# One transformer block chain on one core: the router rewritten, and in the experts' loop the second product moved behind the next chunk's first product

## Chip, cores and metric

One core of a Trainium2 chip runs the kernel. The metric is the device time of one execution in microseconds, lower is better; times are medians over several runs. The chip's profiler recorded one execution of the kernel before, and all rows below come from that record.

## What is computed

A batch of 256 tokens with 1024 features passes two layers of a first block (attention, layer norms, a squared-ReLU MLP) and then one layer of a second block. That layer modulates the tokens, mixes them (retention and latent attention side by side), and ends with a mixture of experts. Only this last part is touched:

```python
u = modulate(rmsnorm(h, norm2), sh2, sc2)             # u = rmsnorm(h) * (1 + sc2) + sh2
h = h + g2 * hier_moe(u, ...)
# hier_moe: 4 groups of 8 experts; the best group by t @ w_grp + b_grp,
# in it the best two experts by t @ w_exp + b_exp, gates from their softmax
hid = silu(t @ w1[e]) * (t @ w3[e])                   # 1024 -> 256, twice
out = out + (hid * gate[:, e]) @ w2[e]                # 256 -> 1024
return rmsnorm(h, final_norm)
```

The router so decides which of the 32 experts each token uses; every expert's weights are 3 MB of 32-bit numbers.

## The kernel before

The kernel is written engine by engine, with an order fixed by hand and counting semaphores between the engines. Everything that comes before the router streams weights through a ring of four 1 MB slots: SP issues the load of block b when block b−4 has been split (`lo_ready`), ScalarE and VectorE split each half into a high and a low part, and TensorE forms three products for one.

**Router.** The last product of the mixer (B_WO) ends by tile of 128 tokens (`tile_ready`). VectorE adds it to the residual and scales the row (`residual`, L2387), ScalarE makes the squares and the root, TensorE turns the tile (`turn_rows`, L1210) and forms the logits (L1221). The shift of the modulation is added later: TensorE turns it into columns with one-column products (`shift_columns`, L1228), multiplies it with the router's weights (L1237) and spreads that row (L1243), VectorE adds it when it takes the logits (L2415), and ScalarE adds it as a bias of four small copies when it takes a gathered half (`take_gathered`, L1782). VectorE finds the best experts up to `mask_ready` (L2452). TensorE then forms the positions (L1255 to L1259), which stand behind eight products that put the residual into the output banks (L1251). VectorE writes the selection matrix, TensorE gathers the chunk's tokens with it (L1266), ScalarE copies them to `xe`.

**Experts' loop.** Experts are taken in quads (four experts side by side in TensorE's columns), a quad's tokens in chunks of 32 per expert. How many chunks a quad has is known only after routing; the loop runs over all chunks, in order of quads. For each chunk TensorE does, in this order: `up(0)` with w1 (L1300), `up(1)` with w3 (L1302), half of the gather for the next chunk, `combine` of the chunk before into the output banks (L1282), turning of the hidden rows and gates, the other half of the gather, and the second product with w2 (L1326, called `down` after the change). VectorE and ScalarE make `hid`, the turned copy, and after the second product y, its rounded part and the rest.

**Loads of the experts.** w3 and w2 of a quad have one set of four slots each; w1 has two, and GpSimd copies the second into the first (L584). SP issues all loads in this order:

```python
for s in range(1, QUADS):                                # L471 to L482
    done = sp.value_load(tabs[0:1, s - 1:s], ...)        # chunks up to the end of quad s-1
    sp.wait_ge(S["w3_used"], done);  load_w3(s, 0..3)
    sp.wait_ge(S["w2_used"], done);  load_w2(s, 0..3)
    sp.wait_ge(S["w1_moved"], 4 * s + 1);  load_w1(s + 1, 0..3)
```

`w3_used` is signalled after `up(1)`, `w2_used` after the second product, `w1_used` after `up(0)`; GpSimd copies w1 of quad s once it has landed and the last chunk of quad s−1 has signalled `w1_used`, and `up(0)` waits for `w1_moved` of all four copies. The tiles in the trace: w1 lies in exp_ring; w3 in stage, mod and twice big; w2 in big, v_tm, mod and, as the last of the four, o_tm. Every one of these loads has line L438.

Of the kernel before, what the change touches and what calls it, by code (L numbers as in the profile page):

```python
# [8 lines left out]
D = 1024  # L9
KT = D // 128  # L10
# [104 lines left out]
def program(nc, A):  # L115
# [3 lines left out]
    with ctx:  # L119
# [124 lines left out]
        lg_shift = carve(1, 36)  # L244
# [46 lines left out]
        def sem(name):  # L291
# [14 lines left out]
            r_stat r_rstd rows_ready r_row0 r_out res_ready m_ready sq2_done u_done cols_mm cols_done crow_mm crow_done lg_ready lg_copied lg_max lg_exp lg_m2 lg_e2 mask_ready pos_ready trips_ready  # L306
# [48 lines left out]
        def _(sp):  # L355
# [68 lines left out]
            for b, w, c in ((B_RV, w_in, 2048), (B_RG, w_in, 3072), (B_GR, w_in, 4800), (B_GM, w_in, 5824),  # L424
                            (B_RO, A["w_ret_o_2"][0, :, :], 0), (B_MO, A["w_mla_o_2"][0, :, :], 0)):
                for i in range(4):
                    half, k = divmod(i, 2)
                    load(b + i, w[512 * k:512 * k + 512, cols(c + 512 * half, 512)].rearrange("(k p) n -> p k n", p=128))
            for i in range(4):
                load(B_WO + i, w_row_tiles(A["w_out_2"][0, :, :], 2 * i, cols(0, D)))  # L430

# [17 lines left out]
            sp.wait_ge(S["st_ready"], 4)  # L449
            load_w3(0, 0)  # L450
            sp.wait_ge(S["xh_ready"], 20)
            load_w3(0, 1)
            sp.wait_ge(S["yret_ready"], QT)
            load_w3(0, 2)
            sp.wait_ge(S["mla_merged"], 2 * QT)
            load_w3(0, 3)
# [10 lines left out]
            sp.wait_ge(S["cols_done"], 2)  # L467
# [120 lines left out]
        def _(pe):  # L588
# [604 lines left out]
            for q in range(QT):  # L1193
                for i in range(2, 4):
                    for k in range(2):
                        half_ready(B_WO + i, k)
                        for half in range(2):
                            last = out_part(i, k, half, q)
                        if q == 1:
                            last.then_inc(S["half_used"], 1)  # L1200
                if q == 0:
                    last.then_inc(S["tile_ready"], 1)
# [5 lines left out]
            def turn_rows(q):  # L1208

                pe.wait_ge(S["m_ready"], q + 1)  # L1210
                tile_to_feature_major(o_tm, q)
                return groups[0]

            def logits(q, turned_at, between=lambda: None):

                for kt in range(KT):
                    if kt % 4 == 0:
                        emptied(turned_at - 2 + kt // 4)
                    if kt == 4:
                        between()  # L1220
                    last = pe.matmul(pp[:, q, 0:36], q_t[:, kt, q * 128:(q + 1) * 128], w_rt[:, kt, :],  # L1221
                                     start=(kt == 0), stop=(kt == KT - 1))
                return last

            def shift_columns(out, shift):

                for k in range(KT):
                    last = pe.matmul(out[:, k:k + 1], shift[:, k, :], con("ones", 1)[:, 0:1], start=True, stop=True)  # L1228
                last.then_inc(S["cols_mm"], 1)
# [5 lines left out]
            pe.wait_ge(S["cols_done"], 1)  # L1235
            for k in range(KT):
                pe.matmul(acc[0:1, 1, 0:36], modc[:, 0, k:k + 1], w_rt[:, k, :], start=(k == 0), stop=False)  # L1237
            pe.matmul(acc[0:1, 1, 0:36], con("ones", 1)[:, 0:1], brow[0:1, 0:36], start=False, stop=True)\
                .then_inc(S["crow_mm"], 1)

            def every_row():
                pe.wait_ge(S["crow_done"], 1)
                pe.matmul(pp[:, 0, 64:100], con("ones", 1), brow[0:1, 0:36], start=True, stop=True)\  # L1243
                    .then_inc(S["crow_mm"], 1)
# [4 lines left out]
            for q in range(QT):  # L1249
# [20 lines left out]
            busy(1, tp[:, 0, :])  # L1270
            pe.wait_ge(S["cols_done"], 2)
# [23 lines left out]
            with pe.Fori(0, chunks) as i:  # L1295
                quad = pe.value_load(tabs[0:1, bass.ds(i + 8, 1)], min_val=0, max_val=QUADS - 1)
                pe.wait_ge(S["w1_full"], 64)
                pe.wait_ge(S["w1_moved"], quad * 4 + 1)
                pe.wait_ge(S["xe_done"], i * 2 + 2)
                up(0, lambda e, cols: w1_slots[:, e, cols]).then_inc(S["w1_used"], 1)  # L1300
                pe.wait_ge(S["w3_full"], quad * 64 + 64)
                up(1, lambda e, cols: w3_slots[e][:, cols]).then_inc(S["w3_used"], 1)  # L1302

                pe.wait_ge(S["sel_ready"], i + 2)
                pe.wait_ge(S["y0_low"], i + 1)
                gather(0)
                combine(0)
                pe.wait_ge(S["y1_low"], i + 1)
                combine(1)

                pe.wait_ge(S["gsel_ready"], i + 1)
                pe.wait_ge(S["hid_done"], i + 1)
# [5 lines left out]
                gather(1)  # L1318

                pe.wait_ge(S["w2_full"], quad * 64 + 64)  # L1320
                pe.wait_ge(S["turned_done"], i + 2)
                for half in range(2):
                    pe.wait_ge(S["xe_done"], i * 2 + 3 + half)
# [6 lines left out]
                    last.then_inc(S["y0_ready" if half == 0 else "w2_used"], 1)  # L1330
            pe.wait_ge(S["y0_low"], chunks + 1)
# [7 lines left out]
        def _(act):  # L1339
# [403 lines left out]
            def router_rows(q):  # L1743
                act.wait_ge(S["m_ready"], q + 1)
                act.wait_ge(S["r_rstd"], 2 + q + 1)
                act.activation(u_tm[:, q, :].rearrange("p (k j) -> p j k", k=KT),
                               o_tm[:, q, :].rearrange("p (j k) -> p j k", k=KT), ACT.Identity,
                               scale=rstd[:, q:q + 1]).then_inc(S["u_done"], 1)
# [4 lines left out]

            router_squares(0)
            router_root(0)
            router_rows(0)
            router_turned(0)
            act.wait_ge(S["cols_mm"], 1)
            act.activation(modc[:, 0, :], acc[:, 0, 0:8], ACT.Copy).then_inc(S["cols_done"], 1)
            router_squares(1)  # L1760
            router_turned(1)
            act.wait_ge(S["crow_mm"], 1)
            act.activation(brow[0:1, 0:36], acc[0:1, 1, 0:36], ACT.Copy).then_inc(S["crow_done"], 1)
            router_root(1)
            act.wait_ge(S["crow_mm"], 2)
            act.activation(lg_shift, pp[:, 0, 64:100], ACT.Copy).then_inc(S["crow_done"], 1)
            router_rows(1)
            act.wait_ge(S["cols_mm"], 2)
            act.activation(modc[:, 1, :], tp[:, 1, 0:8], ACT.Copy).then_inc(S["cols_done"], 1)
# [9 lines left out]
            act.wait_ge(S["trips_ready"], 1)  # L1779
            chunks = act.value_load(tabs[0:1, 7:8], min_val=QUADS, max_val=CHUNKS)  # L1780

            def take_gathered(half):  # L1782
                for j in range(4):
                    kt = 4 * half + j
                    last = act.activation(xe[:, kt, 0:128], y_bank[half][:, 128 * j:128 * j + 128], ACT.Identity,
                                          bias=modc[:, 1, kt:kt + 1])
                last.then_inc(S["xe_done"], 1)
# [4 lines left out]
            with act.Fori(0, chunks) as i:  # L1792
                act.wait_ge(S["w3_used"], i + 1)
                act.activation(silu_e, up_bank[:, 0:256], ACT.Silu).then_inc(S["silu_done"], 1)
                act.wait_ge(S["xe_ready"], i * 2 + 3)
                take_gathered(0)
                act.wait_ge(S["turn_ready"], i + 1)
                act.activation(turned[:, 0:256], turn_bank[:, 0:256], ACT.Copy)
                act.activation(turned[:, 256:512], turn_bank[:, 256:512], ACT.Copy,
                               accum_out=slot_gate[:, 0:1]).then_inc(S["turned_done"], 1)  # L1800
                act.wait_ge(S["xe_ready"], i * 2 + 4)
                take_gathered(1)
                act.wait_ge(S["y0_scaled"], i + 1)
                act.activation(y_hi[:, 0, :].rearrange("p (a b) -> p a b", a=4), y_f[0], ACT.Copy)\
                    .then_inc(S["y0_done"], 1)
                act.wait_ge(S["y1_scaled"], i + 1)
                act.activation(y_hi[:, 1, :].rearrange("p (a b) -> p a b", a=4), y_f[1], ACT.Copy)\
                    .then_inc(S["y1_done"], 1)
# [822 lines left out]
```

## Time and profile before

| | us |
|---|---|
| median of 3 timed runs | 1246.61 (1245.98 to 1246.78) |
| the profiled execution | 1241.35 |
| its span on the core | 1239.5 |
| TensorE busy in the span | 1146.1 (92%) |
| VectorE busy | 726.8 (59%) |
| ScalarE busy | 517.0 (42%) |
| GpSimd busy | 107.4 (9%) |
| bytes read from memory | 281.87 MB, 229 GB/s over the span |

The profile divides the span into 40 slices of 31 us and gives for each the busy share of the engines, the clock that TensorE was granted, and what the 16 DMA engines moved. Busy shares are means over stages with different limits, so a stage is read from its own stretch: its order of time, its waits, and the time between issue and landing of its loads. Matmuls overlap each other, so the time between the starts of two groups tells more than their sum. A load is issued by SP when its waits are met; it lands when its semaphore has been raised.

### The profile page before, as it was taken

Reading aid. Unit: us, or ns where it says so; the run is one execution under the profiler, and the core shown is the slowest. Engines: PE = TensorE matmul, PEld = TensorE weight load, DVE = VectorE, ACT = ScalarE, POOL = GpSimd, SP = SyncE. Lnnn points to the kernel's source line nnn. Section 1 sums busy time; section 2 is a strip of 40 time slices with the busy share of each in tenths; the row PEclk is TensorE's granted clock in tenths of the full one; section 3 lists DMA queues with packets and bytes.
Section 4 is the critical chain, followed back from the end, with each engine's and each line's share of the span. In section 5 each row is a group of like instructions: output and inputs, shape, how many; then the busy total and the mean of one; then the engine's idle time right before and its main releaser. Section 6 shows DMA issues by size and latency. Waiting matters only on the chain. (4 is left out here: it accounts for less than half of the span.)

```text
span 1239.5 us, 19079 instructions
## 1 busy us (share of the span) xinstructions
PE 1146.1 (92%) x7759; PEld 947.1 (76%) x7760; DVE 726.8 (59%) x1081; ACT 517.0 (42%) x919; POOL 107.4 (9%) x123
## 2 busy tenths in 40 slices
PE   7998999999899999999998998999999999787665
PEld 5986799999699879999978777888878856454333
DVE  3578787778766577787787233655455533323223
ACT  3567444434545554334445231345543433323112
POOL 5000000110000000100000000000000022222220
PEclk9999999999999999999999977999999799999888
DMA  9942377877573237877746411545547838999995
GB/s 274 288 171 80 125 261 282 298 275 270 165 247 108 100 128 250 309 275 273 284 142 148 148 56 35 170 141 171 170 169 275 332 145 358 416 371 415 422 422 231
DMA packets 120741, 285.04 MB, mean 230 GB/s; under 512 B 11581, under 2 KB 72250, under 8 KB 108000
## 3 DMA queue, kind: packets, MB, share of 16 engines
q1 hardware_dynamic: 110608, 248.77, 56.0%
q0 software_dynamic: 10064, 35.32, 8.8%
q8 instruction: 47, 0.77, 0.3%
q14 instruction: 22, 0.18, 0.0%
HBM read 281.87 MB, written 2.20 MB: 229 GB/s over the span
## 5 line engine op out<-in xcount | busy, mean ns | idle before, releaser
L1878 DVE TENSOR_TENSOR w_lo<-ring,w_hi 128x1024 fp32r<-128x1024 f32 (+1 forms) x272 | 319.4, 1210 | 94.6 <-ACT w_hi L1413 86.3
L1413 ACT ACTIVATE w_hi<-ring 128x1024 fp32r<-128x1024 f32 (+1 forms) x272 | 277.5, 1050 | 149.5 <-PE acc L645 133.9
L643 PE MATMUL pp<-x_hi,w_hi 128*128 128x256 f32 x896 | 260.4, 291 | 2.3 <-DVE x_lo L1863 2.1
L644 PE MATMUL pp<-x_lo,w_hi 128*128 128x256 f32 x896 | 256.4, 286 | 0.0
L645 PE MATMUL pp<-x_hi,w_lo 128*128 128x256 f32 x896 | 256.2, 286 | 0.0
L643 PEld LDWEIGHTS pp<-x_hi,w_hi 128*128 128x128 f32 x896 | 174.8, 195 | 11.3 <-issue 6.3
L644 PEld LDWEIGHTS pp<-x_lo,w_hi 128*128 128x128 f32 x896 | 174.9, 195 | 1.4 <-issue 0.2
L645 PEld LDWEIGHTS pp<-x_hi,w_lo 128*128 128x128 f32 x896 | 174.7, 195 | 0.0
L643 PE MATMUL acc<-w_hi,x_hi 128*128 128x512 f32 (+2 forms) x320 | 127.9, 400 | 5.3 <-DVE x_lo L1863 4.1
L644 PE MATMUL acc<-w_lo,x_hi 128*128 128x512 f32 (+2 forms) x320 | 123.0, 384 | 0.0
L645 PE MATMUL acc<-w_hi,x_lo 128*128 128x512 f32 (+2 forms) x320 | 122.9, 384 | 0.0
L643 PE MATMUL acc<-w_hi,hid_hi 128*128 128x512 f32 x256 | 100.0, 391 | 0.0
L644 PE MATMUL acc<-w_lo,hid_hi 128*128 128x512 f32 x256 | 100.0, 390 | 0.0
L645 PE MATMUL acc<-w_hi,hid_lo 128*128 128x512 f32 x256 | 99.6, 389 | 0.0
L1575 ACT ACTIVATE scr<-pp 128x512 f32<-128x512 f32 x32 | 19.1, 598 | 145.9 <-PE pp L645 145.9
L1290 PE MATMUL pp<-exp_ring,k_t 128*32 128x256 f32 x640 | 44.2, 437 | 35.2 <-POOL exp_ring L584 32.8
L643 PEld LDWEIGHTS acc<-w_hi,x_hi 128*128 128x128 f32 x320 | 60.4, 189 | 20.5 <-DVE x_lo L1863 5.8
L584 POOL COPY exp_ring<-exp_ring 128x2048 f32<-128x2048 f32 x28 | 54.4, 1959 | 176.0 <-DMA exp_ring<-in_w_dram 89.4
L644 PEld LDWEIGHTS acc<-w_lo,x_hi 128*128 128x128 f32 x320 | 60.5, 189 | 11.8 <-issue 1.4
L645 PEld LDWEIGHTS acc<-w_hi,x_lo 128*128 128x128 f32 x320 | 60.3, 189 | 11.7
L1290 PEld LDWEIGHTS pp<-exp_ring,k_t 128*32 128x32 f32 x640 | 23.0, 126 | 58.9 <-issue 47.4
L2133 DVE TENSOR_TENSOR scr<-scr 128x512 f32<-128x512 f32 x32 | 22.1, 692 | 75.0 <-ACT scr L1575 75.0
(377 smaller groups left out, 1823.9 us busy)
## 6 DMA issues: line engine op xcount, KB each, us to landing
ring<-in_w_up_dram SPq DMA_DIRECT2D x32, 1024.0 KB, 5.4
ring<-in_w_down_dram SPq DMA_DIRECT2D x32, 1024.0 KB, 6.8
exp_ring<-in_w_dram SPq DMA_DIRECT2D x32, 1024.0 KB, 17.7
stage<-in_w_ada_dram POOLq DMA_DIRECT2D x48, 512.0 KB, 6.4
ring<-in_w_in_dram SPq DMA_DIRECT2D x24, 1024.0 KB, 5.2
big<-in_w_dram SPq DMA_DIRECT2D x24, 1024.0 KB, 15.4
mod<-in_w_dram SPq DMA_DIRECT2D x16, 1024.0 KB, 15.4
ring<-in_w_in_a_dram SPq DMA_DIRECT2D x12, 1024.0 KB, 14.0
```

The lines of the kernel that those rows point to most:

```text
L584: pool.tensor_copy(w1_slots[:, e, :], w1_slots[:, 4 + e, :]).then_inc(S["w1_moved"], 1)
L643: pe.matmul(out, lhs[0], rhs[0], start=start, stop=False)
L644: pe.matmul(out, lhs[0], rhs[1], start=False, stop=False)
L645: return pe.matmul(out, lhs[1], rhs[0], start=False, stop=stop)
L1290: last = pe.matmul(up_bank[32 * e:32 * e + 32, 256 * part:256 * part + 256], xe[:, kt, 32 * e:32 * e + 32], weight(e, slice(256 * kt, 256 ...
L1413: act.activation(shaped(high_half(b, k), raw), raw, ACT.Copy).then_inc(S["hi_ready"], 1)
L1575: act.activation(relu[:, v % 2, :], pp[:, v % 2, :], ACT.Relu).then_inc(S["relu_done"], 1)
L1878: dve.tensor_tensor(shaped(low_half(b, k), raw), raw, shaped(high_half(b, k), raw), ALU.subtract).then_inc(S["lo_ready"], 1)
L2133: dve.tensor_tensor(h, h, h, ALU.mult).then_inc(S["sq_done"], 1)
```

## The change

Four edits, all in the last part of the kernel.

1. **Early loads.** SP's loads of w3 of quad 0 are issued inside the stream of ring loads (after B_GR+1, B_RO+2, B_MO+1 and B_WO+1), each with the wait for its slot, instead of behind the last ring load.
2. **Router.** The row that the router and the experts get is finished before it is turned: VectorE multiplies the scaled row by the root and adds the shift (`shift`), ScalarE only copies it into the rows for the gather. So `shift_columns`, the two small rows and their copies go; the bias of the logits becomes a ninth product; `take_gathered` is one copy of half a tile. The second tile's residual is formed in two halves. ScalarE loads the table for the root ahead, with a dummy operation.
3. **Residual products.** Of the eight products of L1251 four stand behind the logits, the other four behind the gathers.
4. **Loop.** The second product of a chunk is done in the next chunk's turn of the loop, behind that chunk's `up(0)` and ahead of its `up(1)`; VectorE's and ScalarE's steps on y move with it. The first chunk's part ahead of it and the last chunk's second product are written out outside the loop. SP's loop and GpSimd's loop stay as they are.

The core of the diff:

```diff
             for b, w, c in ((B_RV, w_in, 2048), ...):
                 for i in range(4):
                     ...
                     load(b + i, ...)
+                    if b + i == B_GR + 1:
+                        sp.wait_ge(S["st_ready"], 4)
+                        load_w3(0, 0)
+                    elif b + i == B_RO + 2:
+                        sp.wait_ge(S["yret_ready"], QT)
+                        load_w3(0, 2)
+                    elif b + i == B_MO + 1:
+                        sp.wait_ge(S["xh_ready"], 20)
+                        load_w3(0, 1)
             for i in range(4):
                 load(B_WO + i, w_row_tiles(A["w_out_2"][0, :, :], 2 * i, cols(0, D)))
+                if i == 1:
+                    sp.wait_ge(S["ret_merged"], 2 * QT)
+                    load_w3(0, 3)
...
-            tile0 = turn_rows(0)
-            shift_columns(acc[:, 0, 0:8], mod[0:1, 3072:4096].rearrange("a (k j) -> a k j", k=KT))
-            logits(0, tile0)
-            tile1 = turn_rows(1)
...
-            logits(1, tile1, every_row).then_inc(S["lg_ready"], 1)
-            shift_columns(tp[:, 1, 0:8], mod[0:1, 3072:4096].rearrange("a (j k) -> a k j", k=KT))
-            for q in range(QT):
-                for half in range(2):
-                    pe.matmul(acc[:, 2 * q + half, :], ident, h_tm[:, q, 512 * half:512 * half + 512],
+            for q in range(QT):
+                last = logits(q, turn_rows(q))
+            last.then_inc(S["lg_ready"], 1)
+            residual_in(0)
             pe.wait_ge(S["mask_ready"], 1)
...
             gather(0)
             gather(1)
+            residual_in(1)
             pe.wait_ge(S["trips_ready"], 1)
...
-            with pe.Fori(0, chunks) as i:
+            with pe.Fori(1, chunks) as i:
                 quad = pe.value_load(tabs[0:1, bass.ds(i + 8, 1)], min_val=0, max_val=QUADS - 1)
                 pe.wait_ge(S["w1_moved"], quad * 4 + 1)
                 pe.wait_ge(S["xe_done"], i * 2 + 2)
+                first_up()
+                quad_before = pe.value_load(tabs[0:1, bass.ds(i + 7, 1)], min_val=0, max_val=QUADS - 1)
+                pe.wait_ge(S["w2_full"], quad_before * 64 + 64)
+                pe.wait_ge(S["turned_done"], i + 1)
+                down()
                 pe.wait_ge(S["w3_full"], quad * 64 + 64)
+                third_up()
                 pe.wait_ge(S["sel_ready"], i + 2)
                 pe.wait_ge(S["y0_low"], i + 1)
                 gather(0)
                 combine(0)
                 pe.wait_ge(S["y1_low"], i + 1)
+                gather(1)
                 combine(1)
                 pe.wait_ge(S["gsel_ready"], i + 1)
                 pe.wait_ge(S["hid_done"], i + 1)
+                turn()
+            pe.wait_ge(S["w2_full"], 64 * QUADS)
+            pe.wait_ge(S["turned_done"], chunks + 1)
+            pe.wait_ge(S["xe_done"], chunks * 2 + 2)
+            down()
...
+            def shift(q):
+                dve.wait_ge(S["r_rstd"], 2 + q + 1)
+                dve.scalar_tensor_tensor(o_tm[:, q, :], o_tm[:, q, :], rstd[:, q:q + 1], mod[:, 3072:4096],
+                                         ALU.mult, ALU.add).then_inc(S["u_ready"], 1)
```

## Rows read from the trace of the kernel before

**Rows 1.** The page, 40 slices: TensorE's clock and the DMA engines' busy share, in tenths.
```profile
PEclk9999999999999999999999977999999799999888
DMA  9942377877573237877746411545547838999995
```

**Rows 2.** Windows, experts' loop: stretch, length, granted clock, DMA share, GB/s.
```profile
1045.10:1049.30 4.20, 1.00 0.24 43
1049.30:1109.40 60.10, 0.94 1.00 416
1109.40:1113.20 3.80, 1.00 0.24 47
1113.20:1223.20 110.00, 0.88 1.01 418
```

**Rows 3.** Chain that ended last, late loop: start, length, what.
```profile
1164.40 3.68 PE tp L1326 x32
...
1169.42 24.69 DMA o_tm<-in_w_dram
...
1199.25 24.67 DMA o_tm<-in_w_dram
```

**Rows 4.** SP in order of time, first w3 load of quads 1 and 2.
```profile
1013.17 0.33 SPq L438 DMA_DIRECT2D stage<-in_w_dram  x1
...
1047.72 0.33 SPq L438 DMA_DIRECT2D stage<-in_w_dram  x1
```

**Rows 5.** The ring's loads, 840 to 975 us: issue to landing.
```profile
DMA to landing us min/median/max: 4.8/5.1/5.9
```

**Rows 6.** ScalarE in order of time, 905 to 945 us.
```profile
916.91 1.09 ACT L1389 ACTIVATE x_hi<-tp 128x512 fp32r<-128x512 f32 x2 [2.12 <-PE tp L605]
...
930.15 1.06 ACT L1413 ACTIVATE w_hi<-ring 128x1024 fp32r<-128x1024 f32 x1 [2.23 <-PE acc L645]
```

**Rows 7.** TensorE in order of time, router and first chunks.
```profile
987.33 3.96 PE L1228 MATMUL tp<-consts,mod 1*128 1x1 f32 x16
991.22 6.75 PE L1251 MATMUL acc<-h_tm,consts 128*128 128x512 f32 x8
...
999.81 3.81 PE L1266 MATMUL tp<-scr,u_rows 128*128 128x128 f32 x32
...
1027.11 0.40 PE L1290 MATMUL pp<-stage,k_t 128*32 128x256 f32 x1 [0.91 <-DMA big<-in_w_dram]
```

**Rows 8.** VectorE and ScalarE in order of time, router.
```profile
991.74 0.23 DVE L2451 TENSOR_TENSOR scr<-scr 128x64 f32<-128x64 f32 x1
999.04 0.17 DVE L2470 SCALAR_TENSOR_TENSOR now<-pp,scr 128x8 f32<-128x8 f32 x1 [7.07 <-PE pp L1259]
...
1003.77 2.18 ACT L1785 ACTIVATE k_t<-tp,modc 128x128 f32<-128x128 f32 x8 [10.19 <-PE tp L1266]
```

**Rows 9.** Windows, TensorE in the router: stretch, length, busy (instructions), clock, DMA, GB/s.
```profile
977.00:997.20 20.20, 20.20 (x82) 0.50 0.85 337
```

**Rows 10.** Chain that ended last, first chunk.
```profile
1003.00 0.47 ACTq L1780
...
1006.00 7.11 PE pp L1290 x128
1013.11 1.98 PE tp L1266 x16
...
1019.17 3.62 PE tp L1326 x32
```

**Rows 11.** GpSimd in order of time: copies of w1.
```profile
1009.83 7.58 POOL L584 COPY exp_ring<-exp_ring 128x2048 f32<-128x2048 f32 x4 [34.01 <-PE pp L1290]
...
1204.11 2.01 POOL L584 COPY exp_ring<-exp_ring 128x2048 f32<-128x2048 f32 x1 [0.39 <-DMA exp_ring<-in_w_dram]
```

**Rows 12.** Windows on L1290, first products of three quads; columns as in rows 9.
```profile
1082.70:1088.10 5.40, 5.28 (x64) 0.68 1.02 426
1176.20:1182.30 6.10, 5.89 (x64) 0.55 1.01 420
1206.20:1211.30 5.10, 4.99 (x64) 0.72 1.02 424
```

More of the change, by code:

```diff
@@ L1218, in logits, with residual_in @@
                         emptied(turned_at - 2 + kt // 4)
[L1219 to L1229, printed above, removed]
-            tile0 = turn_rows(0)
-            shift_columns(acc[:, 0, 0:8], mod[0:1, 3072:4096].rearrange("a (k j) -> a k j", k=KT))
-            logits(0, tile0)
-            tile1 = turn_rows(1)
[L1235 to L1244, printed above, removed]
-            logits(1, tile1, every_row).then_inc(S["lg_ready"], 1)
-            shift_columns(tp[:, 1, 0:8], mod[0:1, 3072:4096].rearrange("a (j k) -> a k j", k=KT))
-            for q in range(QT):
+                    pe.matmul(pp[:, q, 0:36], q_t[:, kt, q * 128:(q + 1) * 128], w_rt[:, kt, :],
+                              start=(kt == 0), stop=False)
+                return pe.matmul(pp[:, q, 0:36], con("ones", 1), brow[0:1, 0:36], start=False, stop=True)
+            def residual_in(q):
                 for half in range(2):
@@ L1293, in up, with first_up, third_up, turn @@
                 return last
-            with pe.Fori(0, chunks) as i:
[L1296 to L1299, printed above, removed]
+            def first_up():
                 up(0, lambda e, cols: w1_slots[:, e, cols]).then_inc(S["w1_used"], 1)
-                pe.wait_ge(S["w3_full"], quad * 64 + 64)
+            def third_up():
                 up(1, lambda e, cols: w3_slots[e][:, cols]).then_inc(S["w3_used"], 1)
[L1304 to L1312, printed above, removed]
+            def turn():
                 for f in range(2):
@@ L1317, in _, with down @@
                 last.then_inc(S["turn_ready"], 1)
-                gather(1)
-                pe.wait_ge(S["w2_full"], quad * 64 + 64)
-                pe.wait_ge(S["turned_done"], i + 2)
+            def down():
                 for half in range(2):
-                    pe.wait_ge(S["xe_done"], i * 2 + 3 + half)
                     for f in range(2):
@@ L1777, in _ @@
             act.activation(ratio, gap, ACT.Exp).then_inc(S["lg_e2"], 1)
-            act.wait_ge(S["trips_ready"], 1)
-            chunks = act.value_load(tabs[0:1, 7:8], min_val=QUADS, max_val=CHUNKS)
             def take_gathered(half):
[L1783 to L1787, printed above, removed]
+                act.activation(xe[:, 4 * half:4 * half + 4, 0:128], y_bank[half].rearrange("p (a b) -> p a b", a=4),
+                               ACT.Copy).then_inc(S["xe_done"], 1)
             for half in range(2):
@@ L2505, in _, with gated, next_slots @@
             base = n[0]
-            with dve.Fori(0, chunks) as i:
+            def gated():
+                dve.tensor_tensor(by_slot(gsel), by_slot(sel), gate_now[:, :].unsqueeze(2).to_broadcast([128, 8, SLOTS]),
+                                  ALU.mult).then_inc(S["gsel_ready"], 1)
+            def next_slots(at, quad):
+                dve.tensor_copy(of_tile(gate_now), gates[:, :, bass.ds(quad * 4, 4)])
+                dve.tensor_tensor(of_tile(now), posn[:, :, bass.ds(quad * 4, 4)],
+                                  shift_f[:, at].unsqueeze(2).to_broadcast([128, QT, 4]), ALU.subtract)\
+                    .then_inc(S["dve_chain"], 1)
@@ new lines, in rest_output @@
+            def rest_output(half):
+                dve.tensor_tensor(y_lo[:, half, :].rearrange("p (a b) -> p a b", a=4), y_f[half],
+                                  y_hi[:, half, :].rearrange("p (a b) -> p a b", a=4), ALU.subtract)\
+                    .then_inc(S[f"y{half}_low"], 1)
+            quad = dve.value_load(tabs[0:1, 9:10], min_val=0, max_val=QUADS - 1)
+            gated()
+            dve.wait_ge(S["gsel_ready"], 1)
+            next_slots(slice(1, 2), quad)
+            dve.wait_ge(S["dve_chain"], base + 1)
@@ L2508, in _ @@
+            dve.wait_ge(S["xe_ready"], 2)
+            select()
+            dve.wait_ge(S["silu_done"], 1)
+            hidden()
+            dve.wait_ge(S["turned_done"], 2)
+            dve.tensor_scalar(place_t, turned[:, 256:512], 0.0, None, ALU.is_gt)
+            with dve.Fori(1, chunks) as i:
                 quad = dve.value_load(tabs[0:1, bass.ds(i + 9, 1)], min_val=0, max_val=QUADS - 1)
                 dve.wait_ge(S["sel_ready"], i + 1)
[L2510 to L2511 removed]
+                gated()
```

203 lines of the change are left out of this document (124 added, 79 removed).

## The prediction

> **What bounds the kernel now.** I read the page's 40 slices first. From the 35th slice to the 39th (1054 to 1209 us) the DMA digit stands at 9, which it does nowhere else after the first two slices, and TensorE's clock drops to 8 tenths in the last three [rows 1]: the experts' loop is limited by transfers, the stages before it are not. In the 33rd slice the digit is 3, and in the 32nd the clock 7: there the router holds back both. So two stages matter, the router (974 to 1006) and the loop (1006 to 1224).
>
> In the loop the windows show transfers running at 416 to 418 GB/s except in two holes, 4.20 and 3.80 us long [rows 2]. The routing gives ten chunks to eight quads: quads 1 and 3 have two chunks, the others one. The chain of waits for the single-chunk quads repeats a pattern: a load of w2 into o_tm, the products with it (L1326), the next issue. These issues lie 29.83 us apart [rows 3], which is 12 loads of 1 MB at 2.49 us each: the transfers set the pace and the engines fit underneath. The holes are at the quads of two chunks: w3 of the next quad can't be issued before the second chunk has read it (issue of its first load at 1047.72) [rows 4], and by then the queue has run dry.
>
> **The early loads of w3.** The four w3 loads of quad 0 move from behind the last ring load into the stream of ring loads, with their waits, and the ring loads queue behind these. Three waits are met long before. The fourth, xh_ready, comes at 918.0 (the second x_hi eviction), so SP stands before B_MO+2; this load then lands at 925.8 (4.8 us for a ring load, 2.5 for the w3 load ahead of it, 0.5 for issuing that), and ScalarE first reads it at 930.15 [rows 5, 6]. Hidden, with 4.3 us of cover; without that cover it would cost the difference. The quad-0 loads end earlier than now, but nothing waited for them. I take 0.
>
> **The router.** Removed: 32 one-column products (L1228, of which the last 16 take 3.96 us on the path), two small rows, three evictions. Half of the eight residual products (L1251, 6.75 us at half clock) goes behind the gathers. Now the mask is ready at 991.97, but TensorE is in L1228 and L1251 until 997.97 (991.22 + 6.75) [rows 7, 8]. After the change the shift goes into the rows on VectorE (one operation of 1024 columns per tile, 1.2 us), so tile 0's turn starts 2 us later, while tile 1 loses the products between; I take the logits 0.5 us earlier (bounds 0 and 3), at 986.9. The mask follows 4.4 us later (now 4.6, the four scaled copies get lighter), 991.3; half of L1251 (3.4) fits ahead of it. The positions take 1.1 us now (997.97 to 999.04) at full clock, so about 2.3 at half: 993.6. From there to the gathers it is 0.8 us (999.04 to 999.81): 994.4, a gain of 5.4. The gathers take 3.81 at full clock [rows 7, 8]. The clock was at 0.50 from 977 to 997.2, from when TensorE had run out of long products until L1251 had run for some us [rows 9]; I take the rise at the same place, so 2.8 us at half clock do the work of 1.4 and 2.4 follow: 999.6. The other residual half, 1.7 us at full clock, ends at 1001.3. ScalarE's gathered copies (2.18 us now, and held until 1003.77 by the wait for the trips [rows 8]) become two wide ones and lie under it. Reading the number of trips into TensorE's register is hidden now and is not after the change; ScalarE's own reading took 0.47 [rows 10], I take 0.4 (bounds 0 and 0.5). The first product starts at 1001.7, not at 1006.00: **4.3 us won**. At full clock throughout it would be 996.4 (9.6 won), at half clock throughout 1005.6 (0.4 won).
>
> **The loop.** The second product of chunk i−1 (`down`, it alone frees w2) now stands behind the first product of chunk i, and before the third one. In a quad of two chunks that is good: w3 is free one product (3.5 us) earlier. But look at the first product of a new quad: it waits for w1_moved, that is for w1 of that quad to land and be copied by GpSimd, and w1 comes behind w2 in the same queue. So w2's slots, which have no second buffer, are held while w1 is transferred, copied and used, and SP has the next w2, w1 and w3 queued behind this one wait. The cycle of a single-chunk quad becomes a chain, from one w2 issue to the next:
> - issue to the fourth load landed on an empty queue: 4.8 + 3 × 2.49 = 12.3 [rows 3, 5] (upper bound 13.9: issue at 1013.17, first use at 1027.11, with other loads behind) [rows 4, 7];
> - w2 landed (1169.42 + 24.69 = 1194.11) to the last w1 copy done (1204.11 + 2.01): 12.0 [rows 3, 11];
> - start of the first product: 0.1;
> - first product: 3.55 at full clock (half of 7.11) [rows 10], but 4.99 to 5.89 where TensorE had waited for the copy (four quads, three shown), at a mean clock of 0.55 to 0.72 [rows 12]; it will wait longer, so 5.5 (bounds 3.5 and 7.0);
> - `down` to the next issue: 3.7 [rows 3].
>
> Sum 33.6 us against 29.83: the queue is empty for 3.8 us per quad. For a quad of two chunks, TensorE is the chain: from one w2 issue 0.8 (w3 landing, quad 1 only) + 3.5 + 6.1 + 3.5 + 3.5 + 3.5 + 6.1 + 3.5 + 3.7 = 34.1, or 33.2 in quad 3, with 7.1 us for two products and 6.1 us for gathers, combine and turn (1013.11 to 1019.17) [rows 10].
>
> From the first product at 1001.7: w2 of quad 1 issues 18.7 us later (GpSimd's copies begin 3.8 us after the first product and take 7.6 [rows 11], then 0.1 + 3.5 + 3.7); then 34.1 (quad 1), 33.6 (2), 33.2 (3), and 33.6 each for 4, 5 and 6; the last load lands after 12.3. Sum 232.7, so 1234.4. Before, it landed at 1199.25 + 24.67 = 1223.92 [rows 3], 217.9 after the first product. **The loop loses 14.8 us**; with the router, the first w3 load of quad 2 still comes 6 us sooner; quads 2 and 4 to 6 give that back and more. What follows the last load (15.6 us) is the same in both. VectorE's and ScalarE's steps on y are only written in another order; they lie under the third product as now under the next chunk's first.
>
> The Trainium skill ("DMA: Bandwidth & Descriptors", section "Anatomy of one DMA") gives about 2.0 us of fixed cost for a transfer on GpSimd's path; here the ring loads, from SP, show 4.8 − 2.49 = 2.3 [rows 5]. By the page's figure the loop would come out some 2 us shorter, an estimate. The skill's "Trainium Kernel Development and Optimization", section "Best Practices", asks for double buffers to overlap transfers with compute; this speaks against holding a single w2 longer.
>
> **Sum.** −4.3 + 14.8 = +10.5 us on the profiled run's 1241.35 us (span 1239.5). The timed runs' median lies 5.3 us above that run; I carry that over: 1246.6 + 10.5 = 1257.1.
>
> **Rivals.**
> - *The release doesn't bind* (faster). If w2 were free before w3's 9.94 us are transferred, the queue would stay full, and the change would keep the router's 4.3 us and some 7 of the holes' 8 us: 1235.6. The point of decision is copy + first product + `down` + restart of the queue against 9.94. The rows give 2.1 + 5.5 + 3.7 + 2.4 = 13.7, and 11.7 with a warm first product, so it speaks against it; for it speaks only that I have read the order of waits from the code and no row shows it. Chance 0.11.
> - *Warm first products.* The same chain with 3.5 us: four cycles give back 8 us, 1249.1. Against it: every first product after a wait was slow [rows 12]. Chance 0.08, split between same and slower.
> - *Router at full clock:* 9.6 won, 1251.8. TensorE has less to do there than now, when it was slow. Chance 0.06.
> - *The router does not do what it says:* half clock throughout, 0.4 won, 1261.0; or, with the loads' 13.9 in place of 12.3 as well, 1266. Chance 0.08.
>
> **How the numbers follow.** My forecast has 0.67. The upper bounds (7.0 for a first product, 13.9 for the loads) in all four cycles would add 12 us, the lower ones take off 8; half of each, with the router's bounds, gives 1247 to 1264. That leaves out the faster rival and the far end of the last one. About 0.2% (2.5 us) is what a measurement of this kernel can tell from no change. Faster 0.11; same 0.07 (half of the warm case and the low edge of mine); slower 0.82.
>
> **What would show it.** In the changed trace: position products near 991 to 993 and the first w1 product near 1002; w3 of quad 2 issued about 6 us earlier than 1047.72; in the last three quads w2 issues 33 to 34 us apart instead of 29.83, the transfers stopping for some 4 us before each, and w2's products directly behind a slow first product. The prediction is wrong if those issues stay 29.8 us apart, or if the first product of a quad doesn't wait for GpSimd's copy.

## The result, and the profile after

| | before | after |
|---|---|---|
| timed runs, median (lowest to highest), us | 1246.3 (1242.0 to 1246.8) | 1259.85 (1254.6 to 1261.7) |
| ratio after/before, 95% interval | | 1.0119 (1.0095 to 1.0144) |
| span of the profiled execution, us | 1239.5 | 1259.9 |
| first w1 product to the last w2 landing, us | 217.9 | 236.0 |

The changed kernel is 1.2% slower, some 13.5 us by the medians. All medians and ratios here and below are of fast runs; that leaves out one run alone, of 6276 us, of the kernel called r1 below. The line numbers have moved: `up` is L1277 (was L1290), `down` L1299 (L1326), the gather L1253 (L1266), the residual products L1233 (L1251), SP's loads L429 (L438), GpSimd's copies L587 (L584).

The page's 40 slices, 31.5 us each: TensorE's clock, to be read against [rows 1], and what the DMA engines moved in each slice.

```profile
PEclk9999999999999999999989967999999799797778
...
GB/s 273 280 168 72 130 262 276 296 289 256 181 211 135 83 121 297 282 288 299 242 114 121 167 34 67 183 159 196 201 228 206 234 301 326 362 373 382 389 400 166
```

The same line of the page of before:

```profile
GB/s 274 288 171 80 125 261 282 298 275 270 165 247 108 100 128 250 309 275 273 284 142 148 148 56 35 170 141 171 170 169 275 332 145 358 416 371 415 422 422 231
```

From the 35th to the 39th slice the clock falls from 9, 9, 9, 8, 8 tenths to 7, 9, 7, 7, 7, and the last two of these move 389 and 400 GB/s, where they had moved 422. A few per cent are missing in slices that had been full, and TensorE waits longer in them.

The chain that ended last, late in the loop (start, length, what); it answers to [rows 3]:

```profile
1187.38 5.61 PE pp L1277 x64
1192.99 3.48 PE tp L1299 x32
1196.49 0.33 SPq L429
...
1199.39 16.89 DMA exp_ring<-in_w_dram
1216.33 1.89 POOL exp_ring L587
...
1220.83 5.95 PE pp L1277 x64
1226.78 3.48 PE tp L1299 x32
1230.29 0.33 SPq L429
...
1231.61 11.02 DMA o_tm<-in_w_dram
1242.84 3.52 PE tp L1299 x16
```

Before, this chain held only w2's transfer and the products with it. Now it runs through every member of the wait that the prediction named: w1 lands (exp_ring), GpSimd copies it, a slow first product, `down`, and only then SP issues the next w2. Two such issues lie 1230.29 − 1196.49 = 33.8 us apart; before it was 29.83.

Windows around the last two of these issues (stretch, length, busy us of PE, PEld, DVE, ACT and POOL with instructions, clock, DMA share, GB/s); they answer to [rows 2]:

```profile
1194.60:1198.40 3.80, 3.80 (x60) 1.66 (x56) 2.22 (x4) 1.26 (x2) 0.00 (x0) 1.00 0.23 41
1198.40:1228.40 30.00, 15.10 (x156) 9.54 (x152) 2.67 (x7) 2.33 (x6) 7.57 (x4) 0.72 0.99 414
1228.40:1232.30 3.90, 3.90 (x64) 1.74 (x60) 2.33 (x4) 1.26 (x2) 0.00 (x0) 1.00 0.23 44
```

Between two holes of 3.8 and 3.9 us stand 30 us at full rate, the same twelve loads as before. Another view says it from the queue's side: loads of the loop into one tile (count, size, median us from issue to landing), first of before, then of after.

```profile
o_tm<-in_w_dram SPq DMA_DIRECT2D x7, 1024.0 KB, 24.3
```
```profile
o_tm<-in_w_dram SPq DMA_DIRECT2D x7, 1024.0 KB, 11.0
```

This tile holds the last of w2's four slots. Its loads land sooner after their issue, and the kernel is slower: with the other three loads of w2 ahead of it, 24 us mean that more stood in the queue, and 11 us that nothing else did. (The loads of w3 stand behind w1 and land no sooner: 20.1 us into `stage` in the median, 17.8 before.)

The first products of four quads, windows on L1277 (columns PE, PEld, clock, DMA share, GB/s), to be read against [rows 12]:

```profile
1086.70:1093.30 6.60, 6.39 (x64) 2.93 (x64) 0.57 1.01 421
1121.90:1127.00 5.10, 3.66 (x64) 1.98 (x64) 1.00 1.02 429
1187.30:1193.20 5.90, 5.61 (x64) 2.66 (x64) 0.65 1.01 422
1220.70:1226.90 6.20, 5.95 (x64) 2.74 (x64) 0.61 1.01 423
```

They belong to quads 3, 4, 6 and 7. Quad 4 follows a quad of two chunks and finds its w1 in place: 3.66 us at full clock. The others follow a wait for GpSimd and take 5.6 to 6.4.

### The profile page after: what moved, and what is told of

The parts are those of the page before. It is cut to its first block and busy times, and to the rows that moved or that the text cites. A ratio compares the mean times of both kernels' runs of the same rounds, so it can differ in the third digit from the quotient of the medians.

```text
span 1259.9 us, 18900 instructions
## 1 busy us (share of the span) xinstructions
PE 1144.3 (91%) x7701; PEld 943.4 (75%) x7702; DVE 716.0 (57%) x1084; ACT 492.7 (39%) x841; POOL 107.0 (8%) x123
## 5 line engine op out<-in xcount | busy, mean ns | idle before, releaser
L646 PEld LDWEIGHTS pp<-x_hi,w_hi 128*128 128x128 f32 x896 | 174.8, 195 | 14.5 <-issue 9.4
L1277 PE MATMUL pp<-exp_ring,k_t 128*32 128x256 f32 x640 | 44.9, 443 | 59.8 <-POOL exp_ring L587 59.6
L1277 PEld LDWEIGHTS pp<-exp_ring,k_t 128*32 128x32 f32 x640 | 22.6, 127 | 79.9 <-issue 70.6
L647 PEld LDWEIGHTS acc<-w_lo,x_hi 128*128 128x128 f32 x320 | 60.6, 189 | 11.4 <-issue 0.9
L587 POOL COPY exp_ring<-exp_ring 128x2048 f32<-128x2048 f32 x28 | 53.1, 1905 | 185.0 <-DMA exp_ring<-in_w_dram 132.5
L2558 DVE SCALAR_TENSOR_TENSOR k_t<-tp,slot_gate,mod 128x512 f32<-128x512 f32 x20 | 14.9, 747 | 92.3 <-PE tp L1299 92.3
## 6 DMA issues: line engine op xcount, KB each, us to landing
exp_ring<-in_w_dram SPq DMA_DIRECT2D x32, 1024.0 KB, 14.8
ring<-in_w_in_a_dram SPq DMA_DIRECT2D x12, 1024.0 KB, 14.5
```

The source lines that it names most:

```text
L587: pool.tensor_copy(w1_slots[:, e, :], w1_slots[:, 4 + e, :]).then_inc(S["w1_moved"], 1)
L646: pe.matmul(out, lhs[0], rhs[0], start=start, stop=False)
L647: pe.matmul(out, lhs[0], rhs[1], start=False, stop=False)
L1277: last = pe.matmul(up_bank[32 * e:32 * e + 32, 256 * part:256 * part + 256], xe[:, kt, 32 * e:32 * e + 32], weight(e, slice(256 * kt, 256 ...
L2558: dve.scalar_tensor_tensor(y_f[half], y_bank[half].rearrange("p (a b) -> p a b", a=4), slot_gate[:, 0:1], last_row, ALU.mult, ALU.mult)\
```

## The experiments

Nine kernels, one of them twice, each against the kernel before on the same chip. "Loop" is the time from the first w1 product to the last w2 landing, in the profiled execution.

| kernel | median us | ratio (95% interval) | loop us |
|---|---|---|---|
| after | 1259.85 | 1.0119 (1.0095 to 1.0144) | 236.0 |
| r1: after with the loop of before | 1240.10 | 0.9964 (0.9944 to 0.9983) | 217.8 |
| r2: before with the new loop alone | 1259.59 | 1.0141 (1.0092 to 1.0189) | 236.2 |
| r3: after, `down` ahead of the first product | 1243.11 | 0.9996 (0.9978 to 1.0015) | 220.8 |
| r5: before, w2 held until the first product | 1256.09 | 1.0115 (1.0073 to 1.0156) | 232.4 |
| r6: before, w2 held until the third product | 1290.99 | 1.0369 (1.0332 to 1.0406) | 266.2 |
| r4: after, SP loads next w1 ahead of w2 | 1257.55 | 1.0096 (1.0073 to 1.0119) | 232.5 |
| r8: after, all residual products first | 1259.63 | 1.0113 (1.0091 to 1.0135) | 238.0 |
| r9: after, w3 of quad 0 loaded late | 1260.03 | 1.0120 (1.0097 to 1.0142) | 235.0 |
| r10: r1 with all residual products first | 1238.35 | 0.9957 (0.9939 to 0.9976) | 218.0 |
| r11: r1 once more | 1239.42 | 0.9968 (0.9951 to 0.9984) | 218.3 |

### Which part costs: r1 and r2

r1 puts TensorE's, VectorE's and ScalarE's loop of before into the changed kernel:

```diff
-            with pe.Fori(1, chunks) as i:        # first_up, down, third_up, gather, combine, turn
+            with pe.Fori(0, chunks) as i:        # up(0), up(1), half gather, combine, turn, half gather, second product
```

> The changed kernel with its loop put back to the order of before (all engines), router and early loads as changed. Release theory (the loop holds w2's slots behind the next quad's first product): the loop's loss goes, the router's gain stays: 5 us below before, about 1241, w2 issues of single-chunk quads 29.8 us apart. Rival, early loads or router cost: at or above before, 1246 to 1252. Rival, half clock: no statement other than 1241 either.

r2 is the opposite: the kernel before with nothing but the new loop.

> The kernel of before with only the loop of the change. Release theory: 15 to 18 us above before, about 1263, w2 issues 33 to 34 us apart. Rival, early loads or router cost: within 3 us of before.

Measured: r1 0.36% faster than before, r2 1.41% slower; the two add up to +1.05%, and the whole change measures +1.19%, the same within the intervals. In r2 the w2 issues of single-chunk quads lie 33.1 to 34.4 us apart. The chain of r1, late loop, has the old form again, 29.86 us from issue to issue:

```profile
1170.25 24.71 DMA o_tm<-in_w_dram
1195.09 3.68 PE tp L1336 x32
...
1200.11 24.67 DMA o_tm<-in_w_dram
```

So the router with the early loads wins some 4.5 us (2.1 to 7.0), and the loop alone loses what the kernel loses and the router's gain besides.

### Is it the order of the two products: r3

```diff
+                (quad_before; waits for w2_full, turned_done, xe_done)
+                down()
                 pe.wait_ge(S["w1_moved"], quad * 4 + 1)
-                pe.wait_ge(S["xe_done"], i * 2 + 2)
                 first_up()
-                (quad_before; waits for w2_full, turned_done)
-                down()
                 pe.wait_ge(S["w3_full"], quad * 64 + 64)
                 third_up()
```

> The changed kernel, in the loop only the second product of the chunk before put ahead of the wait for w1 and the first product instead of behind them. Release theory: w2 is free before w1 is needed, w2 issues 29.8 us apart again, about 1241 (1239 to 1244). Rival, half clock (TensorE's work now lies in one piece behind one long wait and starts cold): TensorE has the same work and nearly the same wait, so about 1258. Rival, the other engines' steps on y in the changed loop: unchanged, 1259.

Measured 1243.11 us. The changed kernel stands 1.55% above r1 (1.0119 − 0.9964), r3 0.32%; the loops of the traces are 18.2 and 3.1 us longer than r1's. So this one exchange of two neighbours gives back all but about 3 us. Everything else of the new loop stays: the second product in the next turn of the loop, the steps on y moved, first and last written out. At the single-chunk quads the last w2 load lands 29.8 us after the one before (the issues themselves lie 29.5 and 31.4 us apart), although the first products behind a wait are as slow as in the changed kernel, 5.41, 5.86 and 6.30 us in the last three quads. So slow first products alone do not make the loss: here w2's release stands ahead of them. The windows show no holes at the single-chunk quads any more, and the two at the two-chunk quads:

```profile
1045.00:1050.00 5.00, 5.00 (x64) 3.79 (x57) 0.63 (x1) 0.98 (x2) 5.00 (x4) 1.00 0.29 88
1108.00:1116.00 8.00, 8.00 (x123) 5.64 (x116) 1.52 (x3) 1.43 (x3) 5.73 (x4) 1.00 0.33 113
1116.00:1226.00 110.00, 79.19 (x842) 47.54 (x841) 27.66 (x40) 15.12 (x34) 24.40 (x13) 0.89 1.00 416
```

Against 417 GB/s these two stand still for 5.0 × (1 − 88/417) = 3.9 and 8.0 × (1 − 113/417) = 5.8 us, before for 3.8 and 3.4 [rows 2]: the second is where most of r3's 3 us lie. Two causes can be read in its chain and were not tested apart: after the turn TensorE waits about 0.9 us for the turned copy, for which the old order had half a gather to do (L1292 ends at 1035.91 and `down` starts at 1036.82 in quad 1, and the same again in quad 3), and in quad 3 alone of these two a third product behind a wait for w3 takes 5.35 us, not 3.5.

```profile
1035.46 0.22 PE pp L1290 x2
1035.68 0.23 PE pp L1292 x2
1036.82 3.64 PE tp L1299 x32
...
1090.70 5.35 PE pp L1277 x64
```

### Is the hold enough by itself: r5 and r6

r5 leaves every engine of the kernel before as it was and makes only SP wait longer, for the event that the new order implies:

```diff
-                sp.wait_ge(S["w2_used"], done)
+                sp.wait_ge(S["w1_used"], done + 1)
```

> The kernel of before, one word changed on SP: w2 of the next quad is loaded not when the second product is done but when the first product of the chunk after it is done too; TensorE's order is that of before. Release theory: the hold alone costs. Single-chunk quads: 12.3 + 12.0 + 0.1 + 5.5 + 0.1 = 30.0 us between w2 issues against 29.8, so hardly anything; behind quads 0, 1 and 3 the issue comes 3.5 us later, into an empty queue: 3 to 4 us each. In all 5 to 13 us above before, about 1255. Rival, the loss is TensorE's order or clock: within 2 us of before.

r6 doubles the dose: `w3_used`, `done + 1`, so that a transfer of w3 too must land between one w2 issue and the next.

> The kernel before with one wait of SP changed: w2 of the next quad is loaded only when the third product (w3) of that quad's first chunk is done. TensorE, VectorE and ScalarE are as before; the hold is longer by a transfer of w3 than with the first product. Theory (what counts is what must land between one w2 issue and the next): w2, w1 and w3 are then all on the chain, 12.3 + 9.9 + 9.9 us, and then a third product of 3.7 to 5.4: 36 to 37.7 us for a quad of one chunk and about 39.5 us for one of two; the loop takes 264 us in place of 217.9 and the time is near 1291 (1286 to 1296). Rival (the hold costs once per quad what its product lasts, some 3.5 to 5.5 us, whatever lands in it): 12 to 16 us over the hold until the first product's 1256, so 1268 to 1272. Second rival (the loss is the clock of the products after a wait, not the empty queue): no more than 1262.

Measured 1256.09 and 1290.99 us. r5, with a hold up to the first product but without `down` behind it, loses 14.5 us in the loop by the traces, where the change loses 18.0; by the medians it is 11.4 us above before, and the expectation had 5 to 13. Its last three w2 issues (SP in order of time) are 30.8 us apart, where 30.0 were expected; the changed kernel's 33.8 less a `down` of 3.5 would be 30.3:

```profile
1166.31 0.65 SPq L438 DMA_DIRECT2D o_tm<-in_w_dram  x1
1197.13 0.62 SPq L438 DMA_DIRECT2D o_tm<-in_w_dram  x1
1227.94 0.67 SPq L438 DMA_DIRECT2D o_tm<-in_w_dram  x1
```

So r5 does not lose its time where the change does. By the landings of w2, some 10.6 of its 14.5 us lie behind quads 0, 1 and 3, as its expectation said, and 3.9 at quads 2, 4, 5 and 6, of one chunk, each 0.7 to 1.2 us slower; the change loses 15.4 us at these four and 2.6 at the others. r5 shows that a later release of w2 costs by itself, with TensorE's order as before; that it costs 3 to 5 us at a single-chunk quad needs `down` behind the first product as well.

In r6 the chain runs from w2's issue over w3's landing and the third product to the next issue, 1261.21 − 1225.25 = 36.0 us; the working from the rows said 36 to 37.7, and 1291 us for the whole. Its two quads of two chunks took 41.8 and 41.9 us, where 39.5 were worked out:

```profile
1225.25 0.33 SPq L438
...
1231.27 26.17 DMA big<-in_w_dram
1257.48 3.71 PE pp L1290 x64
1261.21 0.33 SPq L438
```

The loss is not a fixed price per quad: it is the length of the chain from one issue to the next, above all what must land in it, beyond the 29.83 us that the transfers take. And it needs no slow product on the chain: r6's third products run at full clock (3.71 us) and it is the slowest kernel of all.

### Is it w1's place in the queue: r4

```diff
                 sp.wait_ge(S["w3_used"], done)
                 (w3 of quad s)
-                sp.wait_ge(S["w2_used"], done)
-                (w2 of quad s)
                 if s + 1 < QUADS:
                     sp.wait_ge(S["w1_moved"], 4 * s + 1)
                     (w1 of quad s + 1)
+                sp.wait_ge(S["w2_used"], done)
+                (w2 of quad s)
```

> The changed kernel with one thing else: SP issues the next quad's w1 ahead of w2, not behind it (order w3 of quad s, w1 of quad s+1, w2 of quad s). TensorE's order stays that of the change. Theory (w2's release waits for w1's landing and copy because w1 is queued behind w2): in quads of one chunk the first product's w1 has landed a whole quad earlier, so these quads go back to 29.8 us from one w2 issue to the next, not 33.6. The price comes at the two quads of two chunks: w2 of that quad is now third in the queue, the second product of its first chunk has to wait for it, and w3's next load stands behind that; by the same rows each hole there grows from about 4 to about 10 us. So the loop takes some 229 us from the first product to the last w2 landing in place of 236 in the changed kernel, and the time is 1250 to 1254. Rival (the loss comes from TensorE's order itself, or from GpSimd's copy, whatever the order of the loads): singles stay 33 to 34 us apart, the time is 1259 or, with the larger holes, above 1265.

Measured 1257.55 us, above the 1250 to 1254 of the theory and hardly under the rival's 1259; the time alone would not decide. The issues do:

```profile
1164.01 0.43 SPq L429 DMA_DIRECT2D o_tm<-in_w_dram  x1
1193.98 0.43 SPq L429 DMA_DIRECT2D o_tm<-in_w_dram  x1
1224.56 0.43 SPq L429 DMA_DIRECT2D o_tm<-in_w_dram  x1
```

30.0 and 30.6 us apart, where the changed kernel has 33.5 and 33.8: with w1 ahead in the queue the new order of TensorE costs the single-chunk quads almost nothing. The price at the two-chunk quads came as worked out, a little larger (about 10 us of standing still each was expected); the second hole (windows, columns as above):

```profile
1116.00:1127.00 11.00, 10.70 (x113) 5.18 (x114) 3.41 (x5) 1.65 (x3) 2.60 (x2) 0.84 0.10 18
```

The expectation missed in two places. The loop took 232.5 us, not some 229. And it took the last w2 landing as what the tail waits for; that came at 1236.83, but w3 of the same quad, which had stood behind w1 and landed at 1226.91, kept the last chunk's third product until 1226.95, and the last `down` started at 1240.20, 3.4 us after w2's landing.

```profile
1204.35 22.57 DMA big<-in_w_dram
1226.95 6.27 PE pp L1277 x64
...
1240.20 1.96 PE tp L1299 x16
```

### The router's parts: r8, r9, r10 and r11

r8 moves the four residual products back ahead of the positions, r9 the loads of w3 of quad 0 back behind the last ring load; r10 is r1 with r8's edit, r11 is r1 with more rounds.

```diff
-            gather(1)
-            residual_in(1)          # r8, r10: directly behind residual_in(0)
+            gather(1)
```
```diff
-                    if b + i == B_GR + 1:
-                        sp.wait_ge(S["st_ready"], 4)
-                        load_w3(0, 0)      # r9: this and the other three stand behind the last ring load
```

> The changed kernel with all eight residual products ahead of the positions, as before the change; the new router, early loads and new loop stay. It tells what the move of four of them behind the gathers earns. Theory by the changed kernel's rows: four more products at half clock end some 3.1 us after the mask is ready, so the positions start that much later; 1.9 us of residual products leave the path ahead of the first product, and the gathers, 5.4 us there, take 3.8 if the clock rises ahead of them, as it did before: +3.1 - 1.9 - 1.6 = -0.4 us, so the first product comes within 1 us of the changed kernel's and the time is within 2 us of it (about 1259). Then the move earns nothing. Rival (the move is a good part of the router's 5 us): the clock rises no sooner and the first product comes 1.2 to 3.1 us later, 1261 to 1263.

> The changed kernel with the loads of w3 of quad 0 issued where they were before the change, behind the last ring load; router, residual products and loop stay as changed. Theory (nothing waits for these loads, and no ring load becomes late by them): from the router's start to the first product as in the changed kernel, 32.5 us, first third product not waiting for w3, time within 2 us of the changed kernel. Rival (the early loads are where part of the gain at the router comes from, because the queue is clear of them when the router's and the first quads' loads come): the first third product waits for w3 and the loop starts 1 to 4 us later, 1260 to 1263. Second rival (they hold up the ring's last blocks): 1 to 4 us faster.

> The changed kernel with the loop of before, and in the router all eight residual products ahead of the positions: the version without either of the two moves in TensorE's order. In the profiles so far the stretch from the router's first VectorE step to the first product took 32.4, 32.3, 33.3, 30.5 and 32.5 us with four products behind the gathers (mean 32.2) and 30.9 us with all eight ahead. Theory: the loop as before, so about 217.8 us to the last w2 landing; the router 30.9 to 32.2 us; 0 to 1.4 us faster than the old loop with the split, 1239 to 1241. Rival: the 30.9 was a draw of the clock, and the three microseconds of products ahead of the positions count: 1242 to 1244.

> The changed kernel with the loop of before once more, with more rounds, to bound what the router and the early loads earn by themselves: the first time it ran at 0.9964 of before with an interval of 0.9944 to 0.9983 (4.5 us, 2.1 to 7.0). The profile of before that the prediction rests on shows 37.5 us from the router's first VectorE step to the first product, but the three other profiles with the same router show 33.1, 33.3 and 35.8 us, and those with the new router 30.5 to 33.3. If the gain is the difference of the means (34.9 and 32.2), it is 2.7 us, a ratio of 0.998; if the first pair of profiles (37.5 and 32.5) is typical, 5 us, 0.996.

By their ratios r8 and r9 lie within 0.1% of the changed kernel: neither the early loads nor the place of the four products is worth anything that these runs resolve (some 3 us). For the early loads r9's trace says more: the router takes 32.5 us as in the changed kernel, and the first third product does not wait for w3. r10 and r11 differ by 1.1 us with intervals that overlap for more than half their length. r10, 0.43% faster than before (0.24 to 0.61), has the lowest time of all: the new router, and the old order of both the loop and the residual products; it is not told apart from r1 and r11.

## Why the prediction was right

**The loop.** The forecast was a sum of +10.5 us and 1257.0; it measured 1259.85. The chain of the single-chunk quads was put at 33.6 us; it measured 34.4, 32.85, 33.5 and 33.8 in quads 2, 4, 5 and 6. Quad 3, of two chunks, was put at 33.2 and took 33.45. Of the terms, the landing on an empty queue (12.3) measured 12.34 at the end of the loop (1230.29 to 1242.63), w1's landing and copies were as read, and the first product, put at 5.5, took 6.39, 4.98, 5.61 and 5.95. (The 5.89 of [rows 12] is cut short by its window; that product took 6.25 us. The four of before still average 5.6.) At full clock these four products would have taken 3.66 us each, 8.3 us less in all; how much of the loss that would give back, no run shows. The loop lost 18.0 us by the trace, not 14.8. The mis-sized term is quad 1's: 34.1 us predicted, 36.95 measured.

```profile
1013.85 0.33 SPq L429
...
1015.17 12.10 DMA big<-in_w_dram
1027.32 5.35 PE pp L1277 x64
```

Its w3 took 13.4 us from the first issue to landing, not 12.3 (the prediction's upper bound was 13.9), and the third product that waited for it ran partly at half clock, 5.35 us for 3.5. That a third product would be slowed like a first one behind a wait was left out. How this shares out between the first two quads varies: in r2, r8 and r9, with the same loop, quad 1 took 34.7, 33.8 and 35.2 us, but from the first product to quad 2's w2 landing these three lie 2.9, 4.0 and 1.2 us above the forecast, and the changed kernel 3.0.

**What was wrong inside it.** The prediction said that in a quad of two chunks w3 is free one product earlier, and w3 of quad 2 would be issued 6 us sooner: 4.3 from the router and the rest from the loop. SP in order of time, after:

```profile
1049.26 0.33 SPq L429 DMA_DIRECT2D stage<-in_w_dram  x1
```

That is 42.6 us after the first product, against 41.7 before [rows 4] and 39.6 by the prediction's terms. (By the clock of the two executions it is 1.5 us later, but the changed one reached the router 5.7 us later.) The sentence failed in counting: the moved second product still stands ahead of `up(1)`, only behind `up(0)` now, so as many products as before lie ahead of w3's release. The sum for quad 1 counts them rightly; its 3 us are the landing and the slow third product above. The faster rival, which let the change keep some 7 us of the holes, seems to rest on the same count, twice 3.5 us; r3, in which the release does not bind, kept none of them. By r3 the rival would have come near 1243, not 1235.6.

**The tail.** Put at 15.6 us in both; it was 17.3. The last second product now stands alone behind a wait and starts at half clock, 3.52 us (above) against 1.96 in r1's chain.

**The router.** First VectorE step to first product was 37.5 us in the profile of before and 32.4 after, so 5.1 won where 4.3 was predicted, and the steps between came within 0.6 us of the working: mask ready 23.2 us after that step (22.8 predicted), gathers starting after 25.3 (25.9) and lasting 5.44 us (5.2). The first product came at 1006.67, not near 1002 as the prediction's signs had it, because the stretch began 5.7 us later. TensorE in order of time, after:

```profile
993.09 3.78 PE L1233 MATMUL acc<-h_tm,consts 128*128 128x512 f32 x4
997.47 0.41 PE L1242 MATMUL pp<-scr,consts 128*128 128x32 f32 x2 [0.60 <-DVE scr L2486]
999.59 5.44 PE L1253 MATMUL tp<-scr,u_rows 128*128 128x128 f32 x32 [0.81 <-DVE scr L2498]
1004.86 1.88 PE L1233 MATMUL acc<-h_tm,consts 128*128 128x512 f32 x4
```

But the size rested on one execution of a stretch that varies. The same router of before took 37.5, 33.3, 35.8 and 33.1 us in the profiles of before, r2, r5 and r6; the new one 32.4, 32.3, 33.3, 30.5, 32.5 and 32.4 in those of after, r1, r3, r4, r9 and r11. The means differ by 2.7 us, and the timed runs say 4.5 (r1) and 4.0 (r11), the intervals together 2.0 to 7.0. That the one execution gave nearly the right gain was in part luck. The difference inside the old router goes with the granted clock: 0.55 over the logits and what follows in the profile of before, 0.74 in r2's (windows, columns as above; first before, then r2).

```profile
976.00:999.00 23.00, 23.00 (x102) 18.32 (x102) 6.48 (x28) 7.92 (x18) 0.00 (x0) 0.55 0.79 314
```
```profile
980.00:1000.00 20.00, 20.00 (x107) 15.45 (x107) 7.62 (x33) 8.16 (x19) 0.04 (x1) 0.74 0.87 363
```

**The sum.** By the two profiled executions: 18.0 (loop) + 1.7 (tail) − 5.1 (router) + 5.7 = 20.4 = 1259.9 − 1239.5, but for rounding. The 5.7 is not put down to the change: the router's first VectorE step comes at 974.27 and not at 968.54, but over twelve profiles that moment lies anywhere from 968.5 to 976.0, with the old SP order (968.5 to 974.3) or the new (970.2 to 976.0). The medians of the timed runs, free of that one draw, differ by 13.5; the forecast of +10.5 is 3 us short of it, about the size of quad 1's term (2.9); the tail's 1.7 is short too, and the router's gain by the timed runs (4.0 to 4.5) is as forecast.

**The early loads**, put at 0: r9 bears it out, by the times within some 3 us, and by its trace.

**The queue's fixed cost.** Four 1 MB loads on an empty queue took 12.34 us here, 12.34 − 4 × 2.49 = 2.4 above their transfers. The Trainium skill ("DMA: Bandwidth & Descriptors", section "Anatomy of one DMA") has about 2.0 us for GpSimd's path; on SP's path the rows gave 2.3 for a single load before, and four loads gave 2.4 after. The estimate by the page, a loop 2 us shorter, went the wrong way: the loop came out 3.2 us longer than the sum.

## What to carry to other kernels

Before a buffer's last reader is moved behind another step, ask what that step waits for: if it waits for data that is queued behind the refill of the same buffer, the queue runs empty for as long as landing, copy and both steps take beyond the work left in it, 3.8 to 3.9 us a quad here. Check it by the spacing of the issues and by issue-to-landing times, not by engine waits alone: loads of w2 that land sooner after their issue were here the sign of the loss. And where one profiled stretch runs at half clock, take its length from several profiles before a gain is counted on it.

## What the runs showed of the hardware

With half of the residual products moved behind them, the gathers ran partly at half clock: 5.44 to 5.81 us at a mean granted clock of 0.69 to 0.64 in five of six profiles (3.81 us at 1.00 in r4). With all eight products ahead of the positions they took 3.81 us in both profiles (r8, r10), and in all four of the old router. TensorE had been idle for 0.60 us between the residual products and the positions in the changed kernel, and not at all in r8; but r4 had the same 0.60 us and kept the full clock. The difference of 1.6 us is about what the four products moved behind the gathers take there (1.88 us), and it would account for r8's finding that their move earned nothing: from the first VectorE step to the first product the two routers with all eight ahead took 30.9 and 31.1 us, the six with the split 32.2 in the mean. What decides the clock in a single execution of that stretch (0.55 to 0.74 over the same instructions in the old router) stays open.
